# Seven block products in place of eight in two weight quads of the feed-forward

### What is the reference?

```python
D_MODEL, SEQ, D_FF = 2048, 256, 5632
h = rms_norm(x, norm_ffn[l])
x = x + (jax.nn.silu(h @ w_ffn_gate[l]) * (h @ w_ffn_up[l])) @ w_ffn_down[l]
```

### What does the change do?

In iterations 1 to 9 of the eleven, a chunk holds a quad: the same two row tiles of the gate and of the up weights. The quads come in the order `QUADS`. Six of them take eight block products as before. The two at positions 3 and 5 (quads 0 and 1, row tiles 0 to 3) treat gate and up, two row tiles and two token tiles as a 2x2 by 2x2 block product and take seven block products by Strassen's scheme in its form with sums only. VectorE forms the four differences of the token blocks once (`Sf`, split into `SH` and `SL`); it sums the weight blocks of the quad in place in `raw` after the first pieces have been split. The pieces of such a quad are four (two tiles, one, two, two). Three products go to the iteration's own four banks, four open banks of the other four, which are folded into `FO` by one copy on ScalarE and four operations on VectorE, and added when the own banks are evicted in the next iteration. The two sets of four banks change places with each iteration. The loop is unrolled, and some semaphores of other parts are merged.

```diff
+NSUM = 9
+QUADS = [2, 3, 4, 0, 5, 1, 6, 7]
+SEVEN = {3: 0, 5: 1}
+PHASES = [("in1", 44, 1), ("out1", 16, 1), ("ffn", 8, 1), ("ffs", 8 * NSUM, 1), ("ffz", 8, 1), ("down", 44, 1), ("in2", 40, 1),
...
+    SH = at("SH", R0 + 40 * KB, [P, 4, 2, P], F32R)
+    Sf = at("Sf", R0 + 84 * KB, [P, 4, 2, P])
+    SL = at("SL", R0 + 84 * KB, [P, 4, 2, P], F32R)
+    FO = at("FO", FT + 8 * KB, [P, 4, W])
...
+    def gate_and_up(eng, c, gate, up):
+        eng.wait_ge(lo_ready, halves(PLAN["ffs"][0] + c - RAWS + 1))
+        seven = c % 8 in SEVEN
+        eng.dma_start(raw[:, c % RAWS, 0:4:3, :] if seven else raw[:, c % RAWS, 0:2, :], gate).then_inc(landed[c % RAWS], 16)
+        eng.dma_start(raw[:, c % RAWS, 1:3, :] if seven else raw[:, c % RAWS, 2:4, :], up).then_inc(landed[c % RAWS], 16)
+    def piece(c, n):
+        q = halves(PLAN["ffs"][0] + c) + n
+        a, z = ((2, 4), (0, 1), (0, 2), (2, 4))[n] if c % 8 in SEVEN else (2 * n, 2 * n + 2)
+        return q, q % SPLITS, slice(a, z), z - a
+    def piece_hi(eng, c, n):
+        q, s, tiles, m = piece(c, n)
+        if n == 0:
+            land(eng, "ffs", c, 0)
+        if n >= 2:
+            eng.wait_ge(b_sum, 3 * sums_before(c) + (1 if n == 2 else 3))
+        eng.wait_ge(mm_done, q - (SPLITS - 1))
+        eng.activation(whi[:, s, 0:m, :], raw[:, c % RAWS, tiles, :], ACT.Copy).then_inc(hi_ready, 1)
+    def piece_lo(eng, c, n):
+        q, s, tiles, m = piece(c, n)
+        eng.wait_ge(hi_ready, q + 1)
+        eng.tensor_tensor(wlo[:, s, 0:m, :], raw[:, c % RAWS, tiles, :], whi[:, s, 0:m, :].bitcast(F32), ALU.subtract).then_inc(lo_ready, 1)
+    def sums_before(c):
+        return c // 8 * len(SEVEN) + sum(p < c % 8 for p in SEVEN)
+    def block_sums(eng, c):
+        n, w = 3 * sums_before(c), raw[:, c % RAWS, :, :]
+        eng.wait_ge(lo_ready, piece(c, 1)[0] + 1)
+        eng.tensor_tensor(w[:, 0:2, :], w[:, 0:2, :], w[:, 1:3, :], ALU.add).then_inc(b_sum, 1)
+        eng.wait_ge(b_sum, n + 1)
+        eng.tensor_tensor(w[:, 2, :], w[:, 0, :], w[:, 2, :], ALU.add).then_inc(b_sum, 1)
+        eng.wait_ge(b_sum, n + 2)
+        eng.tensor_tensor(w[:, 3, :], w[:, 2, :], w[:, 3, :], ALU.add).then_inc(b_sum, 1)
+    def own_banks(f):
+        n = 4 * (f % 2)
+        return [bank[n + 2], bank[n + 3]], [bank[n], bank[n + 1]]
+    def shared_banks(f):
+        n = 4 - 4 * (f % 2)
+        return bank[n:n + 4]
...
+        for f in range(1, NSUM + 1):
             for c in range(8):
-                w = A["w_ffn_gate"] if c < 4 else A["w_ffn_up"]
-                load(sp, "ffn", c, [(0, W, dyn(w[0], c % 4, f * W))], f)
-                if c >= 4:
-                    block_across(sp, f + (SQ["ffn"] - 1), sg, avT, c - 4)
+                k, cs = QUADS[c], slice(f * W, f * W + W)
+                gate_and_up(sp, 8 * (f - 1) + c, *(A[w][0][2 * P * k:2 * P * k + 2 * P, cs].rearrange("(a p) n -> p a n", p=P)
+                                                   for w in ("w_ffn_gate", "w_ffn_up")))
+                turn_block(f - 1, c)
...
+        def silu_summed(f):
+            act.wait_ge(acc_out[gate_blk(f) % 2], gate_free(f))
+            for j in range(J):
+                act.activation(sg[:, j, :], sg[:, j, :], ACT.Silu, scale=rstd2[:, j:j + 1]).then_inc(ffn_act, 1)
...
+        for f in range(1, NSUM + 1):
+            for pos in range(8):
+                c = 8 * (f - 1) + pos
+                for n in range(4 if pos in SEVEN else 2):
+                    if pos == 7 and n == 1:
+                        act.wait_ge(mm_done, piece(c - 2, 3)[0] + 1)
+                        act.wait_ge(acc_out[gate_blk(f - 1) % 2], gate_free(f - 1))
+                        act.activation(FO[:, 0, :], shared_banks(f)[0], ACT.Copy).then_inc(fold, 1)
+                    piece_hi(act, c, n)
+                if pos == 2 and f > 1:
+                    silu_summed(f - 1)
+                if pos == 6:
+                    gated_hi(f - 1)
...
+        def block_differences():
+            a11, a12, a21, a22 = (avT[:, j, k:4:2, :] for j in range(J) for k in range(2))
+            tt(Sf[:, 0, :, :], a21, a22, SUB).then_inc(x_parts, 1)
+            tt(Sf[:, 1, :, :], a21, a11, SUB).then_inc(x_parts, 1)
+            dve.wait_ge(x_parts, 2)
+            tt(Sf[:, 2, :, :], a11, Sf[:, 0, :, :], SUB).then_inc(x_parts, 1)
+            dve.wait_ge(x_parts, 3)
+            tt(Sf[:, 3, :, :], a12, Sf[:, 2, :, :], SUB).then_inc(x_parts, 1)
...
+        def summed(f):
+            (g0, g1), (u0, u1) = own_banks(f)
+            n = gate_blk(f) % 2
+            dve.wait_ge(fold, 5 * f)
+            tt(sg[:, 0, :], g0, FO[:, 0, :], ADD).then_inc(acc_out[n], 1)
+            tt(sg[:, 1, :], g1, FO[:, 2, :], SUB).then_inc(acc_out[n], 1)
+            tt(av[:, 0, :], u0, FO[:, 3, :], ADD).then_inc(acc_out[1 - n], 1)
+            tt(av[:, 1, :], u1, FO[:, 1, :], ADD).then_inc(acc_out[1 - n], 1)
+        def gated_sum(f):
+            dve.wait_ge(ffn_act, FB + 2 * f)
+            dve.wait_ge(acc_out[(gate_blk(f) + 1) % 2], up_free(f))
             for j in range(J):
-                v = 2 * (B // 2) + 1 + j
-                dve.wait_ge(acc_out[B % 2], f * 2 + v if not isinstance(f, int) else v + 2 * f)
-                dve.transpose(sg[:, j, :], av[:, j, :]).then_inc(sq_dve, 1)
-
-        def ffn(f, first):
-            for h in range(16):
-                split_lo(dve, "ffn", h // 2, h % 2, i=f)
-                if first and h == 1:
-                    x1_block(FB - 1)
-                if first and h == 3:
-                    dve.wait_ge(x1_sq, FB)
-                    ch.link(dve.tensor_reduce(rstd2, ss1.rearrange("p (j f) -> p j f", j=J), AX, ADD))
-                    ts(rstd2, rstd2, 1.0 / D, RMS_EPS, MUL, ADD).then_inc(ms1, 1)
-                if first and h == 3:
-                    x1_lo(2)
-                    for j in range(J):
-                        tr_dve(dve, TB["out1"] + j, part(T1H, 3, j), part(T1L, 3, j), k=j)
-                if first and h == 9:
-
-                    dve.wait_ge(x1_st[0], 32)
-                    dve.wait_ge(x1_st[1], 32)
-                if not first and h == 3:
-                    gated(f - 1)
-                if not first and h == 14:
-                    cols_ = bass.ds(f * 4 - 4, 4)
-                    turned_lo(dve, f + (SQ["ffn"] - 1), T2bH[:, cols_, :], T2bL[:, cols_, :], avT)
-
-        ffn(0, True)
-        with dve.Fori(1, NF) as f:
-            ffn(f, False)
+                stt(av[:, j, :], av[:, j, :], rstd2[:, j:j + 1], sg[:, j, :], MUL, MUL).then_inc(ffn_dve, 1)
+            turn_gated(f)
...
+        def folded(f):
+            n, (_, m5, m7, m6) = 5 * (f - 1), shared_banks(f)
+            dve.wait_ge(fold, n + 1)
+            tt(FO[:, 1, :], m6, FO[:, 0, :], SUB).then_inc(fold, 1)
+            dve.wait_ge(fold, n + 2)
+            tt(FO[:, 2, :], m7, FO[:, 1, :], ADD).then_inc(fold, 1)
+            tt(FO[:, 3, :], m5, FO[:, 1, :], ADD).then_inc(fold, 1)
+            dve.wait_ge(fold, n + 4)
+            tt(FO[:, 1, :], m7, FO[:, 3, :], ADD).then_inc(fold, 1)
...
+        for f in range(1, NSUM + 1):
+            for pos in range(8):
+                c = 8 * (f - 1) + pos
+                if pos in SEVEN:
+                    piece_lo(dve, c, 0)
+                    piece_lo(dve, c, 1)
+                    block_sums(dve, c)
+                    piece_lo(dve, c, 2)
+                    piece_lo(dve, c, 3)
+                else:
+                    piece_lo(dve, c, 0)
+                    piece_lo(dve, c, 1)
+                if pos == 1:
+                    dve.wait_ge(mm_done, halves(PLAN["ffs"][0] + 8 * (f - 1)))
+                    if f == 1:
+                        gated(0)
+                    else:
+                        summed(f - 1)
+                if pos == 2 and f > 1:
+                    gated_sum(f - 1)
+                if pos == 6:
+                    gated_lo(f - 1)
+            folded(f)
...
+        def three(o, hi_, lo, xs, s, t, first, last):
+            mm(o, hi_[xs], whi[:, s, t, :], start=first, stop=False)
+            mm(o, hi_[xs], wlo[:, s, t, :], start=False, stop=False)
+            return mm(o, lo[xs], whi[:, s, t, :], start=False, stop=last)
+        def x_of(k, j):
+            return (slice(None), k, slice(j * P, (j + 1) * P))
+        def eight_products(f, pos):
+            c = 8 * (f - 1) + pos
+            for n in range(2):
+                q, s, _, _ = piece(c, n)
+                pe.wait_ge(lo_ready, q + 1)
+                for t in range(HALF):
+                    for j in range(J):
+                        m = three(own_banks(f)[n][j], T1H, T1L, x_of(2 * QUADS[pos] + t, j), s, t, pos == 0 and t == 0, pos == 7 and t == 1)
+                m.then_inc(mm_done, 1)
+        def seven_products(f, pos):
+            c, r = 8 * (f - 1) + pos, SEVEN[pos]
+            k1, k2, opens, closes = 2 * QUADS[pos], 2 * QUADS[pos] + 1, r == 0, r == len(SEVEN) - 1
+            (g0, g1), (u0, _) = own_banks(f)
```

(239 more changed lines are left out.)

22 lines of the change are left out of this document (7 added, 15 removed).

### What did one profiled run look like?

The page is one execution under the profiler, slowest core; times in us unless marked ns, Lnnn a source line. Parts: engine busy times, 40 slices in busy tenths (PEclk is TensorE's granted clock), DMA queues, the critical chain, the costliest instruction groups (busy, mean ns, idle before and its releaser), DMA issues.

```text
span 2181.4 us, 26577 instructions
## 1 busy us (share of the span) xinstructions
PE 2168.6 (99%) x9943; PEld 1798.5 (82%) x9943; DVE 1342.8 (62%) x1644; ACT 1036.7 (48%) x1290; POOL 218.4 (10%) x376
## 2 busy tenths in 40 slices
PE   9999999999999999999999999999999999999998
PEld 7878888888888888888888888888888888888886
DVE  6676676555555555545566876587766665665446
ACT  6554664544444444444444455445444444544333
POOL 1013024000000000000011362000000000000000
PEclk9999999999999999999999999999999999999999
DMA  9568468676667666676766786766576656755753
GB/s 317 195 179 222 149 242 265 194 229 203 202 187 227 202 202 191 206 235 222 222 202 213 197 224 197 256 214 218 173 212 202 202 188 198 212 180 195 255 203 111
DMA packets 388373, 454.83 MB, mean 209 GB/s; under 512 B 167041, under 2 KB 202257, under 8 KB 387136
## 3 DMA queue, kind: packets, MB, share of 16 engines
q1 hardware_dynamic: 371568, 414.97, 60.7%
q0 software_dynamic: 16432, 38.44, 5.8%
q10 hardware_dynamic: 288, 0.27, 0.0%
HBM read 415.33 MB, written 8.39 MB: 194 GB/s over the span
## 4 chain that ended last, share of the span: by engine, by line
PE 97%; DVE 1%; DMA 1%; issue 0%; ACT 0%; POOL 0%; SPq 0%; DVEq 0%; ACTq 0%
PE bank L407 30%; PE bank L409 30%; PE bank L408 30%; PE bank L421 1%; PE bank L423 1%; PE bank L422 1%; PE bank L2395 1%; PE bank L2382 1%; PE bank L2171 0%; PE bank L440 0%; PE bank L2492 0%; PE bank L2491 0%; PE bank L2490 0%; DMA rTs<-rb 0%; DMA raw<-in_w_in 0%
## 5 line engine op out<-in xcount | busy, mean ns | idle before, releaser
L387 DVE TENSOR_TENSOR wlo<-raw,whi 128x1024 fp32r<-128x1024 f32 x749 | 903.2, 1216 | 679.4 <-ACT whi L380 677.7
L380 ACT ACTIVATE whi<-raw 128x1024 fp32r<-128x1024 f32 x749 | 780.8, 1054 | 780.9 <-PE bank L409 763.5
L407 PE MATMUL bank<-whi,T1H 128*128 128x512 f32 (+1 forms) x2100 | 821.6, 391 | 0.3 <-DVE wlo L387 0.3
L409 PE MATMUL bank<-whi,T1L 128*128 128x512 f32 (+1 forms) x2100 | 814.6, 388 | 0.0
L408 PE MATMUL bank<-wlo,T1H 128*128 128x512 f32 (+1 forms) x2100 | 814.2, 388 | 0.0
L407 PEld LDWEIGHTS bank<-whi,T1H 128*128 128x128 f32 x2100 | 394.3, 188 | 82.7 <-issue 2.3
L409 PEld LDWEIGHTS bank<-whi,T1L 128*128 128x128 f32 x2100 | 394.1, 188 | 81.6
L408 PEld LDWEIGHTS bank<-wlo,T1H 128*128 128x128 f32 x2100 | 394.4, 188 | 79.2
L407 PE MATMUL bank<-whi,T2bH 128*128 128x512 f32 x352 | 136.9, 389 | 0.0
L408 PE MATMUL bank<-wlo,T2bH 128*128 128x512 f32 x352 | 136.9, 389 | 0.0
L409 PE MATMUL bank<-whi,T2bL 128*128 128x512 f32 x352 | 136.9, 389 | 0.0
(11 more groups left out here) (409 smaller groups left out, 1814.4 us busy)
## 6 DMA issues: line engine op xcount, KB each, us to landing
raw<-in_ret_w_in SPq DMA_DIRECT2D x64, 1024.0 KB, 5.4
raw<-in_w_ffn_gate SPq DMA_DIRECT2D x44, 1024.0 KB, 5.2
raw<-in_w_ffn_up SPq DMA_DIRECT2D x44, 1024.0 KB, 5.7
raw<-in_w_ffn_down SPq DMA_DIRECT2D x44, 1024.0 KB, 5.3
raw<-in_attn_w_in SPq DMA_DIRECT2D x40, 1024.0 KB, 5.5
raw<-in_w_in SPq DMA_DIRECT2D x39, 1024.0 KB, 5.3
raw<-in_ret_w_in SPq DMA_DIRECT2D x64, 512.0 KB, 4.6
raw<-in_ret_w_out SPq DMA_DIRECT2D x32, 1024.0 KB, 5.1
```

Source lines behind the costliest of these rows:

```text
L380: eng.activation(hi_[:, s, :, :n], raw[:, c % RAWS, HALF * hf:HALF * (hf + 1), :n], ACT.Copy).then_inc(hi_ready, 1)
L387: eng.tensor_tensor(lo[:, s, :, :n], raw[:, c % RAWS, HALF * hf:HALF * (hf + 1), :n], hi_[:, s, :, :n].bitcast(F32), ALU.subtract).then_in ...
L407: eng.matmul(o, TH[:, kt, xs], hi_[:, s, t, :n], start=first and t == 0, stop=False)
L409: m = eng.matmul(o, TL[:, kt, xs], hi_[:, s, t, :n], start=False, stop=last and t == HALF - 1)
```

### How fast was the old version?

| | |
|---|---|
| time, median of 3 (lowest to highest) | 2182.69 us (2182.31 to 2182.95) |
| the profiled execution's own time, its span | 2183.28 us, 2181.4 us |
| TensorE matmul busy | 2168.6 us (99%) in 9943 |
| VectorE busy | 1342.8 us (62%) in 1644 |
| ScalarE busy | 1036.7 us (48%) in 1290 |
| granted TensorE clock | 0.999 |
| DMA, mean | 209 GB/s, 454.83 MB |
| chain that ended last | TensorE 97%, VectorE 1%, DMA 1% |

### Faster or slower?

New time over old: 0.994, so faster.

| | before | after |
|---|---|---|
| time, median of 6 (lowest to highest) | 2182.77 us (2182.31 to 2183.09) | 2169.98 us (2169.86 to 2170.45) |
| span of the profiled execution | 2181.4 us | 2168.2 us |
| TensorE matmuls | 9943 | 9889 |

The ratio is 0.994, 95% interval 0.993 to 0.995: 12.8 us faster.

What follows compares the result with a forecast made beforehand. The prediction took TensorE, busy throughout the feed-forward, to set the time: 54 matmuls fewer at 0.226 us save 12.2 us from 2182.77 us, less a microsecond or so for added work, giving 2171.5 us, range 2169 to 2180.

Steps and rivals of the forecast that it cites:

- its place in the stream: Feed-forward on TensorE: one matmul every 0.226 us sets the price, so 54 fewer matmuls save 12.2 us.
- a microsecond or so: Whole kernel: nearly the whole 12.2 us saving was expected, less this allowance, giving 2171.5 us.
- VectorE's load: Feed-forward iteration: low parts, weight sums, folding, gating and transposes take about 38 us of 42, fitting with little left.
- piece by piece: Quads with seven products: with four split buffers, every piece is ready some 1 us before TensorE asks for it.
- The step for the folds: End of a feed-forward iteration: copy and folds end some 4 us before the next iteration needs their banks.
- a way to a slower kernel: Eighteen summed quads: VectorE sets the pace, stalls of 1.5 us total 27 us, net 15 slower, 2197 us; chance 0.08.

### Why was the prediction right?

The forecast was 2171.5 us in a range of 2169 to 2180; 2169.98 us was measured, 1.5 us less: about 1 us is an allowance that was not needed, the rest lies outside the stage that was changed.

- The main cause: 54 matmuls fewer on an engine that never rests. The prediction priced each at its place in the stream, 0.226 us from one start to the next, and not at its own duration of 389 ns, and so came to 12.2 us less. The feed-forward, the stage that was changed, became shorter by 480.3 - 468.1 = 12.2 us. With only one of the two quads taking seven products the stage took 474.2 us, with none 480.4: each quad is worth the same, some 6.1 us, and nothing else in the change moves the stage's time by more than 0.1 us. By the duration of one matmul the sum would have been 21 us.
- The prediction took "a microsecond or so" off the saving for the added work. That was wrong: the added work cost nothing. Across the quads with seven products TensorE starts a matmul every 0.227 us, and its list of waits has none in the feed-forward.
- VectorE's load was put at 38 us of an iteration's 42. The trace shows 36.3 us. Its operations are as long as was reckoned, but neighbours with no wait between them overlap: of the 0.68 us of a 128x512 operation out of PSUM, 0.60 lie between two starts (636.87 and 637.47 us).
- The prediction followed each such quad piece by piece (a piece is the one or two weight tiles that are split at a time) and found every piece ready some 1 us before TensorE asks for it. That held: the last piece is ready 0.8 us before it is taken. But this lead is no measure of VectorE's slack, as it is set by the split buffer that TensorE gives back last; VectorE waits 1.4 us just before. With 1.2 us more work on VectorE at each such quad the kernel took 2170.3 us, with 2.5 us more 2187.7 us. So the limit lies between; the lead of 0.3 us that the first of these left at the tightest place puts it at 1.5 us, an estimate. The step for the folds held too: they end at 672.1 us, 4.5 us before the next iteration starts at 676.6, and some 4 us were reckoned.
- The prediction named a way to a slower kernel, TensorE waiting for VectorE at these quads. It is real: with 2.5 us more at each quad those waits stand in the trace, eighteen of them, and the kernel, at 2187.7 us, is 5 us slower than the one before the change.
- The span fell 1.0 us more than the stage, and this part was not forecast. Of it 0.2 us lies before the feed-forward and 0.6 us between the attention's output product and the last product, in code that was not touched: 560.9 us before, 560.3 after. In the profiled execution of the kernel before, TensorE waits once in this stretch for a low part of VectorE, at 1984.9 us, and by the starts of its matmuls loses 0.59 us; the kernel after has no such wait. Over all six traces the stretch took 560.3 us in the two without that wait (seven products in both quads, and in one) and 560.9 to 561.4 us in the four with it. Why VectorE comes late there in some and not in others stays open; to gain on the forecast by it was luck.

On the price of a matmul the Trainium skill, "TensorE: Matmul & The Clock Gate", section "Back-to-back issue gap", gives 131 ns for 512 columns in a stream of weight loads and matmuls and 216 ns as the isolated gap at 2.4 GHz; this trace's float32 stream, with the granted clock at 1.00, has 227 ns, near the second and far from the first, and the trace decides. On VectorE, the Trainium skill, "VectorE: DVE Perf Modes", section "The TRN2 errata", gives (N + 151) / 0.96 ns for a float32 addition of two tensors, 691 ns for 512 elements and, as an estimate from that formula, 1224 ns for 1024; the sums here took 693 and 1226 ns, so the trace agrees.

### What carries over to other kernels?

Where one engine never rests, price what is taken from it by the distance between two starts in a full stream, and ask of what is added only whether it arrives in time at each place. A share of busy time answers that badly: VectorE at 92% was free here, and the step from there to a loss of 17 us was one more operation of 1.2 us at two places of an iteration, with VectorE again about 92% busy. Read the lead of each buffer and the idle time of the engine that fills it, and add the smaller engine's work where that idle time is.

### What was not expected of the hardware?

- A stall of TensorE costs more than its idle time in the profile: with 2.5 us more work on VectorE, two stalls of 0.33 and 1.01 us of idle cost 0.60 and 1.28 us, since the overlap of neighbouring matmuls is lost (0.39 - 0.23 = 0.16 us) and the first matmul after a wait takes 0.50 us, not 0.39 (0.11 us). The one stall of 0.32 us late in the kernel before cost 0.59 us, again 0.27 us more. The loss is read from the starts alone; its split into two parts goes by the ends that the profile gives.
- A wait between two operations of VectorE on what the first wrote costs about 0.1 us. The four folds of an iteration are of one size and form; the second and the fourth wait for the one before them, the third does not. They start 0.72, 0.61 and 0.72 us apart, and two evictions with no wait between them 0.60 us:

```profile
636.87 0.68 DVE L1795 TENSOR_TENSOR sg<-bank,FO 128x512 f32<-128x512 f32 x1
637.47 0.68 DVE L1796 TENSOR_TENSOR sg<-bank,FO 128x512 f32<-128x512 f32 x1
...
669.35 0.68 DVE L1815 TENSOR_TENSOR FO<-bank,FO 128x512 f32<-128x512 f32 x1
670.07 0.69 DVE L1817 TENSOR_TENSOR FO<-bank,FO 128x512 f32<-128x512 f32 x1
670.68 0.68 DVE L1818 TENSOR_TENSOR FO<-bank,FO 128x512 f32<-128x512 f32 x1
671.40 0.69 DVE L1820 TENSOR_TENSOR FO<-bank,FO 128x512 f32<-128x512 f32 x1
```
